# One weight unit moved forward in an eight-core transformer step: the first V group second, with the step-size columns in it, larger first pieces, and a last gate block by tiles

### Which function is being tuned?

```python
h = rmsnorm(x, norm_mix_g)
proj = h @ w_in                     # z, xBC, dt, q, k, v, gate_a, gate_b side by side
xbc = silu(causal_conv4(xbc_raw) + conv_b)          # x, B, C
dt = softplus(dt_raw + dt_bias)                     # 16 columns, one per head
y, h_last = ssd_scan(xs, dt, -exp(a_log), B, C, h0) # Mamba-2 recurrence, 4 groups
y = groupwise_rmsnorm((y + d_skip * xs) * silu(z)) * mnorm_g
o = stick_breaking_attention(q, k_all, v_all)       # 16 heads, 512 cached rows
merged = sigmoid(gate_a) * (y @ w_a) + sigmoid(gate_b) * (o @ w_b)
x = x + merged @ w_out
x = x + (silu(hf @ w_gate) * (hf @ w_up)) @ w_down  # hf = rmsnorm(x, norm_ffn_g)
x = x + sigmoid(rmsnorm(x, norm_ple_g) @ w_ple_gate) * (p @ w_ple)
return rmsnorm(x, final_norm_g)                     # and new k, v, conv and ssm states
```

### Which lines change?

The unit order becomes B0 **v0** x0 C0 z0 x1 z1 B1 x2 C1 z2 x3, k0 z3 q0, k1 q1 v1, and so on. The second unit's split weights have 16 more columns, which hold `w_dt`; v0's products are 272 columns wide and `read_v` takes the 16 logits out with the row scale. The separate step-size products, their turning and their evictions are gone. `w_dt` and the row loads are issued before the second weight unit, and the second split comes after the first row scales. `v_rows` has memory of its own. The first unit and its rows come in two pieces, not five. At the end, the square root takes its scale and its epsilon inside the activation and reads PSUM itself, a small square root is issued ahead of the last one, and the last `pg` block is handled as two single tiles.

```diff
-PIECES = (((0,), (1,), (2, 3), (4, 5), (6, 7)), ((0, 1, 2, 3), (4, 5, 6, 7)), ((0, 1, 2, 3), (4, 5, 6, 7)))
+PIECES = (((0, 1, 2, 3), (4, 5, 6, 7)),) * 3
-BANKS = (0, 1, 2, 3, 4, 5, 6, 0, 1, 2, 3, 4)
+BANKS = (0, 1, 2, 3, 4, 5, 6, 0, 1, 2, 3, 4, 5, 6, 0)
...
         prefix("B", half)
+        if half == 0:
+            prefix("v", 0)
...
-            own("z", g)
+            if g < 3:
+                own("z", g)
...
         prefix("k", u)
+        if u == 0:
+            own("z", NG - 1)
         own("q", u)
-        prefix("v", u)
+        if u:
+            prefix("v", u)
...
-    put(start("x") + 8, ("dt",))
-    put(start("x") + 11, ("dt_turn",))
-    put(start("x") + 14, ("dt_sums",))
+    put(end("v") + 2, ("dt_rows",))
+    put(end("v") + 5, ("dt_sums",))
...
-        z = start("z", g) + 4
+        z = end("x", g) + (5 if g % 2 else 7)
...
-        first = start("k", u + 1) if u < 3 else start("ga")
+        first = start("k", u + 1) + 2 * (u == 0) if u < 3 else start("ga")
...
     def prefix_product(n, i, part):
...
+            w = UC
+            if UNITS[n].i == 0:
+                pe.wait_ge(*S.dt_ready.at("w_lo"))
+                w = UC + NH
...
-    def step_sizes():
-
-        pe.wait_ge(*S.dt_ready.at("w_lo"))
...
-        for rb in range(3):
-            rows = slice(*RBS[rb])
-            last = passes(S.bank[5 + rb][0:2 * NH, 0:rows.stop - rows.start],
-                          [(S.w_dt_parts[:, k, :], h[:, k, rows]) for k in range(KT) for h in (S.h_hi, S.h_lo)])
...
     def read_v(n, i, u):
...
+        if u == 0:
+            m = P if i < CHUNKS else TD
+            act.activation(S.logit[0:m, i, :], src[0:m, UC:UC + NH], ACT.Copy, scale=S.row_rstd[0:m, i:i + 1])
...
     for c in (0, 1, 2):
         square_in(c)
+    root_in(0)
+    step_weights()
     split(1)
-    root_in(0)
+    spread(0)
     square_in(3)
-    spread(0)
...
     def norm_root(what):
         r = S.rstd[("ffn", "ple", "final").index(what)]
-        act.wait_ge(*S.stat_var.at(what))
-        act.activation(r[:, :], r[:, :], ACT.Sqrt).then_inc(S.stat_root.sem, 1)
+        act.wait_ge(*S.stat_done.at(what))
+        act.activation(r[:, :], S.bank[4][:, 0:OWN], ACT.Sqrt, scale=1.0 / D, bias=S.eps[:, 0:1]).then_inc(S.stat_root.sem, 1)
...
+    def last_block_read():
+
+        squares("final", 2, S.x_done.at(2))
+        for t in range(2):
+            act.wait_ge(*S.last_read.at(t))
+            act.activation(S.sg[1][:, t, :], S.gs[1][:, t, :], ACT.Sigmoid).then_inc(S.pg_sig.sem, 1)
+        act.activation(S.sqrt_ahead[:, :], S.eps[:, :], ACT.Sqrt)
+        for t in range(2):
+            act.wait_ge(*S.x_done.at((3, t)))
+            act.activation(S.sq[:, KT - 2 + t, :], S.x[:, KT - 2 + t, :], ACT.Square).then_inc(S.xsq_done.sem, 1)
```

More of the change, by code:

```diff
@@ L119 @@
 UNITS = weight_units()
+LAST_IN_TWO = (0, 1, 2, (3, 0), (3, 1))
 UNIT_AT = {(u.kind, u.i): n for n, u in enumerate(UNITS)}
@@ L167, in end @@
         return 2 * BLOCK_AT[last_block(kind, i)] + 1
-    for rb, r in enumerate((12, 15, 18)):
+    for rb, r in enumerate((10, 14, 16)):
         put(r, ("spread", rb))
     put(11, ("split", 1), ("split_lo", 1))
-    put(18, ("own_rows",))
-    put(start("x") + 8, ("dt",))
-    put(start("x") + 11, ("dt_turn",))
-    put(start("x") + 14, ("dt_sums",))
+    put(start("x"), ("own_rows",))
+    put(end("v") + 2, ("dt_rows",))
+    put(end("v") + 5, ("dt_sums",))
     for s, n in enumerate(SPLIT_UNITS):
@@ L201, in schedule @@
     for c in range(len(CONV_TILES)):
-        done = 2 * BLOCK_AT[last_of_tile(c)] + 1
+        done = 2 * BLOCK_AT[last_of_tile(c)] + 1 if c > 1 else 12 + 4 * c
         for tap in range(TAPS):
-            put(done + tap, ("tap", c, tap))
-        put(done + TAPS - 1, ("conv", c))
+            put(done + tap * (c + 1 < len(CONV_TILES)), ("tap", c, tap))
+        put(done + (TAPS - 1) * (c + 1 < len(CONV_TILES)), ("conv", c))
     for half in range(2):
@@ L218, in schedule @@
         put(first + NE + 2, ("av", u, NE - 2), ("ot", u))
-        put(end("v", u) + 2, ("kv_out", u))
+        put(end("v" if u else "k", u) + 2, ("kv_out", u))
     put(end("v", 3) + 2, ("x_own",))
@@ L304, in build_program @@
 def build_program():
-    nc = bass.Bass("TRN2", target_bir_lowering=False)
+    nc = bass.Bass("TRN2", target_bir_lowering=False, dynamic_dma_scratch_size=1024)
     A, S = {}, Store()
@@ L367, in allocate @@
     S.vec, S.tables, S.ones = sb("vectors_sb", [P, VEC_ALL]), sb("tables_sb", [P, 4 * P]), sb("ones", [P, P])
+    S.eps, S.sqrt_ahead = sb("eps", [P, 1]), sb("sqrt_ahead", [P, 1])
     S.ident, S.tri = S.tables[:, 0:P], S.tables[:, P:2 * P]
@@ L371, in allocate @@
     S.raw = [sb(f"w_raw{n}", [P, UNIT]) for n in range(SLOTS)]
-    S.w_hi = [sb(f"w_hi{n}", [P, KT, UC], F32R) for n in range(2)]
-    S.w_lo = [sb(f"w_lo{n}", [P, KT, UC], F32R) for n in range(2)]
+    S.w_hi = [sb(f"w_hi{n}", [P, KT, UC + n * NH], F32R) for n in range(2)]
+    S.w_lo = [sb(f"w_lo{n}", [P, KT, UC + n * NH], F32R) for n in range(2)]
     S.h_own = sb("h_own", [P, KT, LEAD + OWN])
-    with ExitStack() as here:
-        S.logit_t = sb("logit_t", [2 * NH, ROWS], at=here)
+    S.v_rows, S.v_s = sb("v_rows", [P, CHUNKS, UC]), sb("v_rows_sample", [TD, UC])
     S.y = sb("y", [P, KT, OWN])
     with ExitStack() as here:
-        S.w_dt, S.w_dt_parts = sb("w_dt_raw", [P, KT, NH], at=here), sb("w_dt_parts", [P, KT, 2 * NH], F32R, here)
-        S.w_dt_hi, S.w_dt_lo = S.w_dt_parts[:, :, 0:NH], S.w_dt_parts[:, :, NH:]
+        S.w_dt = sb("w_dt_raw", [P, KT, NH], at=here)
         S.logit, S.mag = [sb(n, [P, CHUNKS + 1, NH], at=here) for n in ("logit", "mag")]
@@ L442, in allocate @@
         S.k_t.append(att("k_t1", [P, 2, ROWS]))
-        S.v_rows, S.v_s = att("v_rows", [P, CHUNKS, UC]), att("v_rows_sample", [TD, UC])
         S.kc, S.vc = att("k_cache", [P, 2, PAST]), att("v_cache_sb", [P, PAST // P, UC])
@@ L478, in allocate @@
     S.conv_done, S.silu_done, S.tails_done = [count(n, convs) for n in ("conv_done", "silu_done", "tails_done")]
-    S.dt_done = count("dt_done", ["logit", "turned", "sums"])
-    S.dt_act, S.dt_ready = count("dt_act", ["w_hi", "mag", "exp"]), count("dt_ready", ["w_lo", "logit_t", "logit", "dta", "end_in", "all"])
+    S.dt_done = count("dt_done", ["sums"])
+    S.dt_act, S.dt_ready = count("dt_act", ["w_hi", "mag", "exp"]), count("dt_ready", ["clear", "w_lo", "logit", "dta", "end_in", "all"])
     S.tp_done = count("tp_done", SSD_TP)
@@ L495, in allocate @@
     S.av_done = count("av_done", keys("av"))
-    S.merge_done, S.x_done = count("merge_done", range(4)), count("x_done", range(4))
+    S.merge_done, S.x_done = count("merge_done", range(4)), count("x_done", LAST_IN_TWO)
     S.xg_done = count("x_gained_done", [(w, i) for w in ("ffn", "ple") for i in range(4)])
-    S.xsq_done = count("x_sq_done", [(w, i) for w in ("ffn", "ple", "final") for i in range(4)])
+    S.xsq_done = count("x_sq_done", [(w, i) for w in ("ffn", "ple") for i in range(4)] + [("final", i) for i in LAST_IN_TWO])
+    S.last_done, S.last_read = count("last_tiles_done", range(1)), count("last_tiles_read", range(2))
     S.sq_added = count("x_sq_added", ("ffn", "ple"))
-    S.stat_done, S.stat_var, S.stat_root, S.stat_ready = [
-        count(n, ("ffn", "ple", "final")) for n in ("stat_done", "stat_var", "stat_root", "stat_ready")]
+    S.stat_done, S.stat_root, S.stat_ready = [count(n, ("ffn", "ple", "final")) for n in ("stat_done", "stat_root", "stat_ready")]
     S.gate_sig, S.act_done = count("gate_sig_done", range(FT // 2)), count("act_done", range(FT // 2))
-    S.pg_sig, S.out_gained = count("ple_gate_sig", range(4)), count("out_gained", range(4))
+    S.pg_sig, S.out_gained = count("ple_gate_sig", LAST_IN_TWO), count("out_gained", LAST_IN_TWO)
     S.y_out, S.y_out_pool = count("y_out", (1, 2)), count("y_out_by_pool", (3,))
@@ L552, in bank_at @@
 def bank_at(m):
-    return BANKS[m] if m < len(BANKS) else (m - len(BANKS)) % 4
+    return BANKS[m] if m < len(BANKS) else (m - len(BANKS) + 1) % 4
 def acc_of(S, n, i):
@@ L560, in acc_of, with last_tile @@
     return S.bank[bank_at(m)]
+def last_tile(S, t):
+    return (acc_of(S, len(UNITS) - 1, 0) if t == 0 else S.bank[5])[:, 0:OWN]
 def x_rows_of(t, rb):
@@ L633, in sync_program @@
     x_rows(2, 1)
-    load(1)
     for c in range(3):
         by_row(c)
+    sp.dma_start(S.w_dt[:, :, :], A["w_dt"]).then_inc(S.dt_in, 16)
+    load(1)
     sp.dma_start(S.tables[:, :], A["tables"]).then_inc(S.const_in, 16)
@@ L642, in sync_program @@
     load(3)
-    sp.dma_start(S.w_dt[:, :, :], A["w_dt"]).then_inc(S.dt_in, 16)
     for ev in SCHEDULE:
@@ L662, in sync_program @@
             sp.wait_ge(*S.read_a.at(last_block("v", u)))
+            sp.wait_ge(*S.read_v.at(last_block("k", u)))
             sp.dma_start(A["k_own"][u], S.k_t[u % 2][:, :, OWN0:ROWS]).then_inc(S.kv_out, 16)
@@ L705, in prefix_product @@
             m = P if i < CHUNKS else TD
```

(107 more changed lines are left out.)

### Where does the old version spend its time?

One profiled execution on the slowest core, in us unless ns is written; L12 is line 12 of the kernel. 1 busy time (PEld: TensorE's weight loads), 2 busy tenths in 40 slices (PEclk: granted clock), 3 DMA queues, 4 the chain that ended last, 5 costly groups with the idle time before them and its releaser, 6 DMA issues.

```text
span 811.3 us, 14613 instructions; the slowest of 8 cores (804.6 to 811.3 us)
## 1 busy us (share of the span) xinstructions
PE 756.0 (93%) x5562; PEld 703.9 (87%) x5562; DVE 313.7 (39%) x596; ACT 185.2 (23%) x316; POOL 42.2 (5%) x85
## 2 busy tenths in 40 slices
PE   4894989999999899999999999999999999999994
PEld 3892979889989789879988988998899999999894
DVE  3428676676575433272073137105311211100024
ACT  4632241320422202332132233113200110000012
POOL 0000010101010100000000000000001110100000
PEclk9996999999999899999999999999999999999997
DMA  8861311202311205012110401306467878867780
GB/s 221 265 198 37 129 74 54 78 2 66 118 53 53 79 1 172 15 53 105 53 67 1 158 15 53 105 1 208 157 217 265 264 269 274 268 229 231 232 293 32
DMA packets 22514, 104.72 MB, mean 129 GB/s; under 512 B 2656, under 2 KB 7200, under 8 KB 13488
## 3 DMA queue, kind: packets, MB, share of 16 engines
q1 hardware_dynamic: 22448, 103.80, 38.9%
HBM read 100.92 MB, written 2.87 MB: 128 GB/s over the span
## 4 chain that ended last, share of the span: by engine, by line
PE 75%; DVE 8%; DMA 7%; issue 4%; ACT 3%; SPq 2%; DVEq 0%; POOL 0%; ACTq 0%; POOLq 0%
PE bank L689 33%; PE bank L729 24%; PE bank L773 4%; DMA x_by_row<-x_rows 3%; PE bank L990 2%; PE bank L955 2%; PE bank L1008 2%; DMA w_raw<-w_units 2%; DMA w_dt_raw<-w_dt 1%; PE bank L893 1%; PE bank L1016 1%; DVE conv_b L1462 1%; SPq L597 1%; PE bank L884 1%; DMA w_raw<-w_down_units 1%
## 5 line engine op out<-in xcount | busy, mean ns | idle before, releaser
L689 PE MATMUL bank<-h_hi,w_hi 128*128 128x384 f32 (+1 forms) x480 | 166.9, 348 | 15.3 <-DVE w_lo L1386 11.9
L689 PE MATMUL bank<-h_lo,w_hi 128*128 128x384 f32 (+1 forms) x480 | 157.6, 328 | 0.0
L689 PE MATMUL bank<-h_hi,w_lo 128*128 128x384 f32 (+1 forms) x480 | 157.4, 328 | 0.0
L689 PEld LDWEIGHTS bank<-h_hi,w_hi 128*128 128x128 f32 x480 | 92.8, 193 | 24.8 <-issue 23.5
L729 PE MATMUL bank<-x_gained,w_raw 128*128 128x144 f32 x832 | 103.0, 286 | 0.8 <-DMA w_raw<-w_units 0.8
L729 PEld LDWEIGHTS bank<-x_gained,w_raw 128*128 128x128 f32 x832 | 102.3, 190 | 1.1 <-issue 1.0
L689 PEld LDWEIGHTS bank<-h_lo,w_hi 128*128 128x128 f32 x480 | 93.3, 194 | 0.5
L689 PEld LDWEIGHTS bank<-h_hi,w_lo 128*128 128x128 f32 x480 | 93.0, 194 | 0.0
L689 PE MATMUL bank<-w_hi,h_hi 128*128 128x256 f32 (+1 forms) x288 | 81.1, 281 | 0.0
L689 PE MATMUL bank<-w_lo,h_hi 128*128 128x256 f32 (+1 forms) x288 | 80.8, 281 | 0.0
L689 PE MATMUL bank<-w_hi,h_lo 128*128 128x256 f32 (+1 forms) x288 | 80.8, 281 | 0.0
(11 more groups left out here) (228 smaller groups left out, 828.1 us busy)
## 6 DMA issues: line engine op xcount, KB each, us to landing
w_raw<-w_units SPq DMA_DIRECT2D x70, 1024.0 KB, 5.4
w_raw<-w_down_units SPq DMA_DIRECT2D x16, 704.0 KB, 5.5
x_by_row<-x_rows SPq DMA_DIRECT2D x8, 512.0 KB, 5.8
k_cache<-k_cache_t SPq DMA_DIRECT2D x4, 512.0 KB, 3.7
v_cache_sb<-v_cache SPq DMA_DIRECT2D x4, 512.0 KB, 4.6
x_in<-x_t SPq DMA_DIRECT2D x2, 768.0 KB, 10.6
x_in<-x_t SPq DMA_DIRECT2D x3, 384.0 KB, 8.4
x_in<-x_t SPq DMA_DIRECT2D x2, 544.0 KB, 13.7
```

Source lines behind the costliest of these rows:

```text
L689: last = pe.matmul(out, lhs, rhs, start=(start and m == 0), stop=(stop and m == len(pairs) - 1))
```

### How fast was the old version?

| | before |
|---|---|
| median of 3 runs | 809.93 us (809.13 to 810.92) |
| profiled execution | 812.79 us, span 811.3 us on core 3, the slowest (others from 804.6) |
| TensorE busy | 756.0 us, 93% |
| VectorE busy | 313.7 us, 39% |
| ScalarE busy | 185.2 us, 23% |
| mean granted clock of the cores | 0.976 to 0.983 |
| HBM read | 100.92 MB |

### What did the forecast say?

TensorE, busy 93% of the span, was taken to set the time. Terms 11.0 + 10.2 + 1.0 + 1.5 - 1.6 - 3.5 - 0.5 - 0.5 = 17.6 us gave 792.3 us; predicted 792 us, range 785 to 799.

### What happened to the run time?

Run time went down by 2.3%.

| | before | after |
|---|---|---|
| median | 810.79 us (10 runs) | 791.38 us (9 runs) |
| ratio after to before | | 0.9765, 95% interval 0.9741 to 0.9789 |
| profiled execution | 812.79 us, span 811.3 us | 789.92 us, span 788.4 us |
| TensorE busy | 756.0 us | 744.0 us |
| granted clock of the cores | 0.976 to 0.983 | 0.986 to 0.989 |

The ratio is 19 us (0.0235 x 810); it is taken from the executions in which no die ran at a lowered clock, the medians from all. The two profiled executions lie 22.9 us apart, since one is at the upper and the other at the lower end of its runs, so lengths taken from the two traces add up to somewhat more than the timed gain.

What follows compares the result with a forecast made beforehand.

Steps and rivals of the forecast that it cites:

- The two large terms: Early, around x0: TensorE's 11.0 us wait for a bank all gone, and the step-size products behind it gone, 10.2 us more.
- the turning of the step sizes by TensorE: Behind the step-size products: their turning vanishes with them, worth about 1 us.
- The place and the cause of the wait: At x0's third block: 11.0 us for a bank VectorE frees only after w_dt has come and two convolution tiles are through.
- The first unit in halves: At the start: the first unit begins later but runs unbroken, taken as 0.5 us lost.
- The wait for the second unit's low part: At the second unit: the 3.4 us wait stays or grows by 0.5, since its load and split come later.
- The bare end of the scan: End of group 3's scan, no longer padded by v0: 3.5 us given back in one or two new waits.
- way to a slower kernel: Scan paced by VectorE throughout, group 3's chain bare ahead of attention: over 20 us back, 813 us; slower by over 0.2%: 0.04.
- The tail: At the end: variance step (about 0.4 us) goes, 1.28 us table load moves ahead, squares queue behind it; only 1.5 us counted.
- The added columns: In the second unit: 16 more columns on each of 216 matmuls cost 1.6 us.

### Why the time came out as predicted, and which steps did not

**The main cause.** The kernel became 2.35% faster (ratio 0.9765, 0.9741 to 0.9789, 19 us) because nine blocks of TensorE work, the first V unit, now stand beside VectorE's longest piece of early work (own rows, then the first two convolution tiles), and because the 48 step-size products (7.6 us at the full clock) are folded into it. TensorE's wait of 11.0 us for a bank there is gone, and with it the half clock behind it: from 60 to 80 us TensorE was busy 9.0 us at a granted clock of 0.66 and is now busy 20.0 us at 1.00. And because TensorE sets the pace there now, the products' removal pays in full. That it sets the pace shows on VectorE, which is through with the two tiles at 70.3 us and then waits 8.7 us for TensorE's first block of x0:

```profile
66.13 4.13 DVE L1460 SCALAR_TENSOR_TENSOR conv_b<-xbc_raw,vectors_sb,conv_b 128x1043 f32<-128x1043 f32 x3
78.98 0.56 DVE L1371 TENSOR_TENSOR xbc_raw<-bank,rstd_rows 128x384 f32<-128x384 f32 x1 [8.72 <-PE bank L699]
```

**The two large terms belong together.** The prediction added 11.0 us for the wait and 10.2 us for the products as if each counted alone. Their sum was right. Up to the start of x1 it had 18.6 us (11.0 + 10.2 + 1.0 - 1.6 - 0.5 - 0.5), and the traces have 19.1 us: x1 starts 7.8 us later after, with 26.9 us of v0 already done (18.1 us by the mean of the eight cores). The 1.0 us among them, for the turning of the step sizes by TensorE, was 0.6 us. But the products had no such worth in the kernel before. With 42 of the 48 left out there, and TensorE's waits ahead of them and ahead of their turning left in, the time fell by 2.4 us only (0.9971, 0.9955 to 0.9987), because TensorE then waited 3.6 us more for VectorE and ran longer at half clock. With 48 of them put back into the kernel after, it rose by about 8.9 us, give or take 3.4 us, near the 7.6 us of their full length. So their price depends on whether TensorE has cover there.

**The place and the cause of the wait.** The prediction put the wait of 11.0 us ahead of x0's third block. That was a misreading: TensorE had by then done four and a half of x0's six blocks, and what stood waiting was the first step-size product, whose bank held x0's first block:

```profile
61.99 0.34 PE L689 MATMUL bank<-h_hi,w_lo 128*128 128x384 f32 x1
73.37 0.50 PE L689 MATMUL bank<-h_hi,w_dt_parts 128*32 128x384 f32 x1 [11.04 <-DVE xbc_raw L1357]
```

As causes it named the late load of the step-size weights and the convolution tiles. With the load, and the order of the splits, changed alone, the wait shrank from 11.0 to 8.2 us and the kernel took the same time (1.0002, 0.9979 to 1.0025). VectorE's convolution work ahead of that bank is what held TensorE for the rest. One rival was not run: the rest of x0, 5.2 us of matmuls (83.6 to 88.8 us) whose banks had nothing left to wait for, stood behind the step-size products. So some of the wait may be due to where these products stood in TensorE's list, and how much of the gain their removal would have brought without the new place of v0 is open.

**The first unit in halves (taken as 0.5 us): mis-sized.** With five pieces put back the kernel took 0.9734 of the time before (0.9709 to 0.9759) instead of 0.9765, 2.5 us less; the intervals overlap, but by the mean of the eight cores x1 starts 1.6 us earlier. The first matmul comes at 15.1 us after, at 7.4 before, and running unbroken from there catches up only in part: the first unit's last matmul starts 2.3 us later.

**The wait for the second unit's low part (taken to stay, plus 0.5 us): wrong.** Its 3.4 us are gone. With the order of loads and splits changed alone they are gone too, and a wait of 2.3 us for row scales stands in their place: the new order brings the row scales and the low part earlier (ready at 38.5 us after, at 41.4 before), and TensorE, which comes 2.3 us later as well, finds it there. In its place v0 waits twice for row scales, 4.6 us together. For the sum this makes 1.2 us lost instead of 0.5.

**The bare end of the scan (taken as 3.5 us in new waits): wrong as placed.** There is no such wait after: TensorE's waits on `dx_end`, which VectorE writes for the scan, are 8.2 us in six, 8.6 us before, and the one new wait in the scan, on `state` at 260 us, is 1.1 us. The prediction did not look at what the two slots by which the first attention was put later are for. With the attention two slots earlier again the kernel took 4.8 us more (0.9824 of the time before, 0.9797 to 0.9852), with a wait of 4.7 us for the last group's `y`. So the mechanism was there, and of the size forecast, but another line of the same change kept it off. The prediction's way to a slower kernel, over 20 us back at this place, is not borne out: even without the two slots it is 4.8 us.

**The tail (taken as 1.5 us): mis-sized.** It is 2.6 us (26.1 against 28.8 us from the first gate matmul to the end; with the old tail on the new kernel it is 28.8 again). The prediction expected the last squares to queue behind the table load. The first of the two does, by 1.2 us, but the last, for which the norm waits, by 0.4 us only: the load ends within 0.1 us of the moment when its input is ready. The Trainium skill ("ScalarE: Activation LUTs", section "What ACT_TABLE_LOAD costs") gives a load 1283 ns and a drain of 1380 ns besides; the trace agrees on the first (1.28 us) and shows no drain here, since the next activation starts 1.29 us after the load began.

**The added columns (1.6 us): right.** At full clock matmuls of 256 columns start 0.118 us apart, those of 272 columns 0.125; 216 times the difference of 6.8 ns is 1.5 us. By the Trainium skill ("TensorE: Matmul & The Clock Gate", section "Wait — 56ns, not 53.3ns?") the spacing at full clock is N / 2.4 GHz + about 2.5 ns, from which an estimate is 0.109 and 0.116 us; the trace is 8% above both, and the difference is the same (6.7 ns by the estimate).

**What was not in the sum.** The scan stretch (start of x1 to the start of v0 before, of k1 after) is 6.2 us shorter on core 3, the slowest in both traces, and much of that is clock: its mean granted clock of 100 to 300 us is 0.97 before and 0.99 after, by an estimate 4 us of 200. By the mean of the eight cores the stretch is 2.7 us shorter. The first head group's last values now fall into v1, whose stretch grows from 25.6 to 29.7 us. The timed total is 19 us, so these partly cancel, and how they split over all runs was not measured. That the forecast of 17.6 us lies so near owes something to luck: 3.5 us that were not given back at the scan and 1.1 us more from the tail stand against the larger cost of the first unit and the losses of clock behind v0's old place.

### What carries over to other kernels?

When a matrix engine waits on a slower one early on, look for an independent unit whose results go out through a third engine, and put it there; the same unit far behind was only occasional padding. Price a dropped piece of work by who sets the pace at its place in the new order, not in the old one: 42 matmuls left out were worth 2.4 us in one order, and 48 of the same kind put back cost about 9 us in the other. And read the small offsets of a schedule together with what was moved away from them: two slots were worth 4.8 us here.

### What did the runs show of the hardware?

TensorE's clock fell without TensorE being idle. The timeline of TensorE after, in v1's first block (start and duration in us):

```profile
353.88 0.40 PE L1012 MATMUL bank<-weights_t,v_rows_sample 16*128 16x32 f32 x2
354.21 1.08 PE L1014 MATMUL bank<-weights_t,v_cache_sb 128*128 128x32 f32 x8
355.22 0.40 PE L1012 MATMUL bank<-weights_t,v_rows_sample 16*128 16x32 f32 x2
355.56 1.08 PE L1014 MATMUL bank<-weights_t,v_cache_sb 128*128 128x32 f32 x8
...
356.79 0.29 PE L699 MATMUL bank<-w_hi,h_lo 128*128 128x256 f32 x1
356.91 0.38 PE L699 MATMUL bank<-w_hi,h_hi 128*128 128x256 f32 x1
357.09 0.42 PE L699 MATMUL bank<-w_lo,h_hi 128*128 128x256 f32 x1
...
360.08 0.41 PE L699 MATMUL bank<-w_hi,h_hi 128*128 128x256 f32 x1
360.29 0.32 PE L699 MATMUL bank<-w_lo,h_hi 128*128 128x256 f32 x1
360.44 0.28 PE L699 MATMUL bank<-w_hi,h_lo 128*128 128x256 f32 x1
```

Ahead of the fall TensorE issued twenty matmuls of 32 columns. Then, from 356.9 to 360.3 us, matmuls of 256 columns start 0.213 us apart instead of 0.118: the lower of the two levels, 1.2 GHz instead of 2.4, for about 1.5 us of loss (granted clock 0.69 on this core from 355 to 360 us). Four of the eight cores show it at this place. In the kernels with v0 second, nearly every core has a mean clock of 0.98 in most of the three stretches of 100 us from 280 us on; before, most stretches from 300 to 500 us have 1.00. By an estimate that is some 3 us given back, two stretches at 1.5 us each. The two-slot experiment did not remove it, and its cause stays open.
